# Seams of a two-sequence encoder block: input tile first, setup behind the first norm, first norms of the next sequence and first FFN weights moved forward

**Profile.** One profiled execution on the slowest core, in us unless ns is written; L12 is line 12 of the kernel. 1 busy time (PEld: TensorE's weight loads), 2 busy tenths in 40 slices (PEclk: granted clock), 3 DMA queues, 4 the chain that ended last, 5 costly groups with the idle time before them and its releaser, 6 DMA issues.

```text
span 3118.1 us, 58537 instructions; the slowest of 8 cores (3096.2 to 3118.1 us)
## 1 busy us (share of the span) xinstructions
PE 2870.2 (92%) x20944; PEld 1597.5 (51%) x20944; DVE 1324.3 (42%) x2381; ACT 1286.1 (41%) x1753; POOL 572.9 (18%) x946
## 2 busy tenths in 40 slices
PE   4899989889998999999968999898899989999998
PEld 3345445555444448448443555455544444584583
DVE  5655435544335121222767553455543352212237
ACT  4255567885223110221452555688842231102124
POOL 4510011221102110111356000112211021101113
PEclk9999999999999999999989999999999999999999
DMA  7332320021334775565354223212014256846732
GB/s 174 75 81 53 70 30 25 29 40 13 36 39 125 92 96 74 69 86 84 126 154 101 69 49 60 40 29 40 15 13 47 60 124 78 106 61 72 99 54 108
DMA packets 262457, 218.25 MB, mean 70 GB/s; under 512 B 65570, under 2 KB 235554, under 8 KB 262180
## 3 DMA queue, kind: packets, MB, share of 16 engines
q0 software_dynamic: 230240, 113.00, 29.2%
q1 hardware_dynamic: 31940, 101.52, 10.0%
HBM read 290.77 MB, written 33.55 MB: 104 GB/s over the span
## 4 chain that ended last, share of the span: by engine, by line
PE 78%; DVE 8%; issue 4%; ACT 4%; DMA 3%; POOL 2%; SPq 1%; DVEq 0%; ACTq 0%; POOLq 0%
PE ps L469 57%; PE ps L711 7%; PE ps L686 4%; PE ps L636 3%; ACT pt L949 2%; PE ps L658 2%; DMA tkr<-rope_tok 1%; PE ps L591 1%; PE ps L457 1%; ACT pt L947 1%; DVE rtmp L1130 1%; PE ps L513 1%; DVE odf L1231 1%; DVE onm L1233 1%; DVE onm L1217 1%
## 5 line engine op out<-in xcount | busy, mean ns | idle before, releaser
L469 PE MATMUL ps<-h2T,wslot 128*128 128x512 bf16 x2816 | 616.9, 381 | 28.8 <-DMA wslot<-w_ffn_up 28.8
L949 ACT ACTIVATE pt<-ps 128x1024 bf16<-128x1024 f32 (+1 forms) x576 | 528.2, 980 | 119.5 <-PE ps L686 118.4
L469 PEld LDWEIGHTS ps<-h2T,wslot 128*128 128x128 bf16 x2816 | 275.4, 98 | 357.4 <-issue 34.6
L469 PE MATMUL ps<-hT,wslot 128*128 128x512 bf16 x1792 | 414.1, 380 | 4.4 <-DVE QT L1143 3.8
L947 ACT ACTIVATE pt<-ps 128x1024 bf16<-128x1024 f32 (+1 forms) x320 | 275.9, 894 | 228.4 <-PE ps L636 179.6
L991 ACT ACTIVATE sg<-ps 128x512 f32<-128x512 f32 x176 | 105.1, 597 | 635.6 <-PE ps L469 635.6
L711 PE MATMUL ps<-V,pt 128*128 128x129 bf16 x4352 | 332.9, 225 | 5.4 <-POOL pt L1527 4.3
L1299 DVE TENSOR_TENSOR hid<-ps,sg 128x512 bf16<-128x512 f32 x176 | 121.6, 691 | 452.6 <-PE ps L469 435.4
L469 PE MATMUL ps<-wslot,hid 128*128 128x256 bf16 x2816 | 309.7, 273 | 0.0
L711 PEld LDWEIGHTS ps<-V,pt 128*128 128x128 bf16 x4352 | 255.2, 100 | 101.9 <-issue 95.5
L469 PEld LDWEIGHTS ps<-wslot,hid 128*128 128x128 bf16 x2816 | 275.1, 98 | 32.5
(11 more groups left out here) (155 smaller groups left out, 3354.8 us busy)
## 6 DMA issues: line engine op xcount, KB each, us to landing
wslot<-w_ffn_gate POOLq DMA_DIRECT2D x44, 512.0 KB, 6.9
wslot<-w_ffn_up POOLq DMA_DIRECT2D x44, 512.0 KB, 9.6
wslot<-w_ffn_down POOLq DMA_DIRECT2D x16, 1408.0 KB, 12.5
xsA<-x SPq DMA_DIRECT2D x32, 512.0 KB, 8.3
xsD<-x SPq DMA_DIRECT2D x32, 512.0 KB, 3.6
y<-ys SPq DMA_DIRECT2D x32, 512.0 KB, 2.6
scr<-stg SPq DMA_DIRECT2D x24, 512.0 KB, 2.9
rtab<-rope_tabs SPq DMA_DIRECT2D x32, 256.0 KB, 4.0
```

The costliest lines, as they stand in the source:

```text
L469: ins = e.matmul(out, lhsT=lh, rhs=rh, start=i == 0, stop=i == n - 1)
L949: e.activation(out=p[:].rearrange("p (m q) -> p m q", m=2)[:, :, 0:w], in_=pair(r).rearrange("p (m q) -> p m q", m=2)[:, :, 0:w], func=AF.Exp,
```

**Timings so far.**

| | before |
|---|---|
| time, median of 3 runs | 3121.15 us (3119.69 to 3123.0) |
| the profiled execution's own time | 3119.67 us |
| span of its slowest core (core 7) | 3118.1 us |
| spans of the 8 cores | 3096.2 to 3118.1 us |
| granted TensorE clock, mean of core 7 | 0.978 |
| PE busy | 2870.2 us (92%) |
| DVE / ACT / POOL busy | 1324.3 / 1286.1 / 572.9 us |
| 0 to 10 us: PE busy, DMA share, GB/s | 0.00 us, 0.55, 69 |
| 10 to 20 us | 0.00 us, 0.99, 195 |
| 20 to 30 us | 2.83 us, 0.98, 231 |
| 30 to 40 us | 5.33 us, 0.97, 212 |
| 40 to 60 us (clock 0.79) | 14.44 us, 1.04, 244 |
| 80 to 100 us | 17.57 us, 0.01, 2 |
| 1560 to 1580 us (clock 0.77) | 6.71 us, 0.59, 159 |
| 1580 to 1600 us (clock 0.72) | 12.48 us, 1.09, 265 |

**Computes.**

```python
h = rmsnorm(x, attn_norm)                      # x: (16, 2048, 1024) f32
proj = h @ w_in                                # diff q,k,v | c_q, c_kv, k_rope | gates A, B
od = rmsnorm(diff_attention(rope(dq), rope(dk), dv, lam), diff_subln) * (1 - lam_init)
q  = rmsnorm(cq, q_norm) @ w_uq                # latent attention, 8 heads
kv = rmsnorm(ckv, kv_norm) @ w_ukv
om = mla_attention(q_nope, rope(q_rope), k_nope, rope(k_r), v)
merged = sigmoid(ga + b0) * (od @ w_o_diff) + sigmoid(gb + b1) * (om @ w_o_mla)
x = x + merged @ w_out
h = rmsnorm(x, ffn_norm)
x = x + (silu(h @ w_ffn_gate) * (h @ w_ffn_up)) @ w_ffn_down      # 2816 hidden
gate = sigmoid(rmsnorm(x, ple_norm) @ w_ple_gate + b_ple_gate)
x = x + (p @ w_ple) * gate
return rmsnorm(x, final_norm)
```

**Modification.** Four things are rearranged; no arithmetic is added or left out.

1. At the start SyncE issues x tile 0, `ident` (with a semaphore of its own) and `gbcA` first, then x tiles 1 to 5, `lgb` and `tkr`, and only then the other constants. The setup on DVE (bias row, `lam`) and the exponential on ACT come after stage `al` of sequence 0, and PE waits for the constants and the bias row ahead of stage `r`.
2. On POOL the 1/rms of x tiles 0 and 1 of sequence 0 comes between the load of `w_lat` and the loads for `mla` and `r0`.
3. For sequence 1 the squares of x tiles 0 and 1, their 1/rms and the first `hnA` come before the last tile's work of stage `g` of sequence 0; x tiles 4 and 5 are loaded ahead of the last store of y.
4. The first gate/up weights of the FFN are loaded ahead of the 1/rms of the FFN norm (stage `d`) rather than behind them.

```diff
@@ -237,6 +237,7 @@
         back = [sem("back%d" % i) for i in range(13)]
         wfull = [sem("wfull%d" % i) for i in range(3)]
         d_const = sem("d_const")
+        d_ident = sem("d_ident")
         d_gbc = sem("d_gbc")
         d_xsA = [sem("d_xsA%d" % i) for i in range(6)]
         d_lgb = sem("d_lgb")
@@ -835,10 +836,12 @@
                 for nh in range(2):
                     w_last[("pg", s, nh)] = B.at[("pl", s, NT - 1, nh)][:2]
 
-            e.wait_ge(d_const, 128)
-            e.wait_ge(c_dve, 3)
+            e.wait_ge(d_ident, 16)
             for s in range(nseq):
                 pe_al(s)
+                if s == 0:
+                    e.wait_ge(d_const, 112)
+                    e.wait_ge(c_dve, 3)
                 pe_r(s)
                 pe_mla(s)
                 pe_diff(s)
@@ -890,8 +893,9 @@
                 e.activation(out=junkA[:], in_=xsA[t % 6][:], func=AF.Square, accum_out=nstat[:, c:c + 1]).then_inc(n_sq, 1)
 
             def act_al(s):
-                square_a(s, 0)
-                square_a(s, 1)
+                if s == 0:
+                    square_a(s, 0)
+                    square_a(s, 1)
                 for i in range(NT + 4):
                     if 2 <= i < NT + 2:
                         t = i - 2
@@ -1011,6 +1015,9 @@
                             if n >= 3:
                                 gone(("pl", s, (n - 3) // 2, (n - 3) % 2))
                             e.activation(out=g2[n % 3][:], in_=bk(b), func=AF.Sigmoid).then_inc(back[b], 1)
+                    if t == NT and s + 1 < nseq:
+                        square_a(s + 1, 0)
+                        square_a(s + 1, 1)
                     if t == 0:
                         norm_out("G", s, 14, h2T)
                     if t > 0:
@@ -1024,11 +1031,11 @@
                         e.activation(out=junkG[:], in_=x1[:, t - 1, :], func=AF.Square,
                                      accum_out=stat[:, c:c + 1]).then_inc(q_sq, 1)
 
-            e.wait_ge(c_lam, 1)
-            e.activation(out=lsm[:, 2:4], in_=lsm[:, 0:2], func=AF.Exp).then_inc(as_, 1)
-            own += 1
             for s in range(nseq):
                 act_al(s)
+                if s == 0:
+                    e.wait_ge(c_lam, 1)
+                    e.activation(out=lsm[:, 2:4], in_=lsm[:, 0:2], func=AF.Exp).then_inc(as_, 1)
                 act_attn(s)
                 act_c(s)
                 act_norm(s, "E", h2T, 2, NT - 2)
@@ -1072,8 +1079,9 @@
                               in_=ptr_bf.rearrange("p (c t) -> p c t", c=8)).then_inc(back[b], 1)
 
             def dve_al(s):
-                e.wait_ge(d_gbc, 16 * (2 * s + 1))
-                normed(s, "A", 0)
+                if s == 0:
+                    e.wait_ge(d_gbc, 16)
+                    normed(s, "A", 0)
                 if s:
                     e.wait_ge(q_y, s * NT)
                 chain(e.memset(ltm[0][:, 672:768], 0.0))
@@ -1363,24 +1371,32 @@
                         final(t - 2)
                 add(NT - 1, 1)
                 final(NT - 2)
+                if s + 1 < nseq:
+                    e.wait_ge(d_gbc, 16 * (2 * s + 3))
+                    normed(s + 1, "A", 0)
                 final(NT - 1)
 
             e.memset(ones[:], 1.0).then_inc(c_dve, 1)
             e.memset(mhalf[:], -0.5).then_inc(c_dve, 1)
-            chain(e.memset(brow[:], 0.0))
-            e.wait_ge(d_const, 128)
-            e.tensor_copy(out=brow[0:1, :], in_=btmp[0:1, :])
-            chain(e.tensor_copy(out=bhi[32:33, :], in_=btmp[32:33, :]))
-            e.tensor_tensor(out=brow[32:33, :], in0=btmp[32:33, :], in1=bhi[32:33, :],
-                            op=ALU.subtract).then_inc(c_dve, 1)
-            e.tensor_tensor(out=lprod[:, 0, :], in0=lamt[:, 0, :], in1=lamt[:, 1, :], op=ALU.mult)
-            chain(e.tensor_tensor(out=lprod[:, 1, :], in0=lamt[:, 2, :], in1=lamt[:, 3, :], op=ALU.mult))
-            e.tensor_reduce(out=lsm[:, 0:2], in_=lprod[:], axis=AX.X, op=ALU.add).then_inc(c_lam, 1)
-            e.wait_ge(as_, 1)
-            chain(e.tensor_tensor(out=lsm[:, 4:5], in0=lsm[:, 3:4], in1=lsm[:, 2:3], op=ALU.subtract))
-            chain(e.tensor_scalar(out=lsm[:, 5:6], in0=lsm[:, 4:5], scalar1=-LAM_INIT, scalar2=None, op0=ALU.add))
+
+            def dve_setup():
+                chain(e.memset(brow[:], 0.0))
+                e.wait_ge(d_const, 112)
+                e.tensor_copy(out=brow[0:1, :], in_=btmp[0:1, :])
+                chain(e.tensor_copy(out=bhi[32:33, :], in_=btmp[32:33, :]))
+                e.tensor_tensor(out=brow[32:33, :], in0=btmp[32:33, :], in1=bhi[32:33, :],
+                                op=ALU.subtract).then_inc(c_dve, 1)
+                e.tensor_tensor(out=lprod[:, 0, :], in0=lamt[:, 0, :], in1=lamt[:, 1, :], op=ALU.mult)
+                chain(e.tensor_tensor(out=lprod[:, 1, :], in0=lamt[:, 2, :], in1=lamt[:, 3, :], op=ALU.mult))
+                e.tensor_reduce(out=lsm[:, 0:2], in_=lprod[:], axis=AX.X, op=ALU.add).then_inc(c_lam, 1)
+                e.wait_ge(as_, 1)
+                chain(e.tensor_tensor(out=lsm[:, 4:5], in0=lsm[:, 3:4], in1=lsm[:, 2:3], op=ALU.subtract))
+                chain(e.tensor_scalar(out=lsm[:, 5:6], in0=lsm[:, 4:5], scalar1=-LAM_INIT, scalar2=None, op0=ALU.add))
+
             for s in range(nseq):
                 dve_al(s)
+                if s == 0:
+                    dve_setup()
                 dve_r(s)
                 dve_mla(s)
                 dve_diff(s)
@@ -1420,14 +1436,12 @@
                     T = (s * 3 + NORM[st]) * NT + t
                     rstd_of(nstat, 4 * (T % 16), n_sq, T + 1, n_rstd)
 
+            def of_x(s, t):
+                T = s * 3 * NT + t
+                rstd_of(nstat, 4 * (T % 16), n_sq, T + 1, n_rstd)
+
             def pool_al(s):
-                def of_x(t):
-                    T = s * 3 * NT + t
-                    rstd_of(nstat, 4 * (T % 16), n_sq, T + 1, n_rstd)
-
                 nonlocal own
-                of_x(0)
-                of_x(1)
                 for i in range(NT + 2):
                     if i >= 2:
                         t = i - 2
@@ -1444,7 +1458,7 @@
                         e.tensor_tensor(out=ltm[t % 2][:, 640:672], in0=kra[t % 2][:], in1=krb[t % 2][:],
                                         op=ALU.add).then_inc(l_kr, 1)
                     if i + 2 < NT:
-                        of_x(i + 2)
+                        of_x(s, i + 2)
 
             def gone(key):
                 b, _, n = B.at[key]
@@ -1480,6 +1494,9 @@
                 wqn, wkn, wv = w_mla(s)
                 if s == 0:
                     load(("lat", s), (parts(("lat", s), (8, 672))[0], wview(w_lat_d)))
+                if s == 0:
+                    of_x(s, 0)
+                    of_x(s, 1)
                 load(("mla", s), (wqn, wview(w_uqn_d)), (wkn, wview(w_kn_d)), (wv, wview(w_v_d)))
                 wr, wrq, wrk = parts(("r0", s), (3, 256), (8, 256), (8, 256))
                 load(("r0", s), (wr, wview(w_uqr_d)), (wrq, wview(w_qc_d)[:, :, 0:256]), (wrk, wview(w_kc_d)[:, :, 0:256]))
@@ -1535,6 +1552,13 @@
                     load_c(j)
                 for nh in range(2):
                     load(("wo", s, nh), (parts(("wo", s, nh), (8, 512))[0], wview(w_out_d)[:, :, nh * 512:(nh + 1) * 512]))
+
+                def load_gu(half, fb):
+                    wg, wu = w_gu(s, half, fb)
+                    fs = slice(fb * 256, (fb + 1) * 256)
+                    load(("gu", s, half, fb), (wg, wview(w_g_d)[:, :, fs]), (wu, wview(w_u_d)[:, :, fs]))
+
+                load_gu(0, 0)
                 pool_norm(s, "E")
                 wdv = w_d_d.rearrange("(f p) n -> p f n", p=128)
 
@@ -1550,9 +1574,8 @@
 
                 for half in range(2):
                     for fb in range(11):
-                        wg, wu = w_gu(s, half, fb)
-                        fs = slice(fb * 256, (fb + 1) * 256)
-                        load(("gu", s, half, fb), (wg, wview(w_g_d)[:, :, fs]), (wu, wview(w_u_d)[:, :, fs]))
+                        if (half, fb) != (0, 0):
+                            load_gu(half, fb)
                         if half == 0 and fb in P_AT:
                             load_p(P_AT.index(fb))
                         if half == 1 and fb >= 4:
@@ -1572,6 +1595,9 @@
                     load(("lat", s + 1), (parts(("lat", s + 1), (8, 672))[0], wview(w_lat_d)))
                 for t in range(NT):
                     T = s * NT + t
+                    if t == NT - 1 and s + 1 < nseq:
+                        of_x(s + 1, 0)
+                        of_x(s + 1, 1)
                     rstd_of(stat, 4 * (T % 16), q_sq, T + 1, q_rstd)
 
 
@@ -1583,13 +1609,6 @@
             def filled(key):
                 b, n, _ = B.at[key]
                 e.wait_ge(full[b], n)
-
-            for out, src in ((ident, ident_d), (vecs, vecs_d)):
-                e.dma_start(out=out[:], in_=src).then_inc(d_const, 16)
-            for i in range(4):
```

(26 more changed lines are left out.)

**Estimate beforehand.** The matmul engine was taken to bound the kernel except at three idle seams; 28 us (FFN entry) + 6 (middle) + 3 (start) + about 1 (clock) gave 38 us off, so 3083 us, range 3070 to 3096.

**After the run.** The edit saved 0.84% of the run time.

The changed kernel takes 0.9916 of the time before (95% interval 0.9887 to 0.9945), which is 3095 us against 3121.15 us: 26 us faster, between 17 and 35. The two undisturbed runs took 3096.48 and 3093.62 us; the chip gave the cores of one die a lower clock in some of the other runs, before and after, and the comparison leaves those out. In the profiled execution the slowest core's span fell from 3118.1 to 3094.9 us.

A forecast was written before the change was run, and what follows sets the result against it.

The forecast's parts named there:

- The FFN term: FFN entry, once per sequence: loading gate/up weights ahead of the norms removes PE's two waits, 28 us off.
- the clock term: Matmuls that no longer follow an idle stretch at a lower clock: about 1 us off.
- how the kernel could come out slower: Stages d and al: early gate/up weights delay w_out and residual tiles, late latent weights stall, setup adds; 3130 us, chance 0.02.
- The middle term: Start of sequence 1: first hnA about 7 us earlier, rope table with 1 MB less competing; 6 us off.
- The start term: Kernel start: about 6 us kept from 13 us earlier first work, 3 us given back for setup; net 3 us.

**Why the prediction's direction and range held, and which of its terms were mis-sized.**

**Main cause.** The kernel is 26 us faster (ratio 0.9916, interval 0.9887 to 0.9945) because the first gate/up weights of the FFN are loaded ahead of the 16 norms. With that load alone moved the kernel took 0.9918 of the time before (0.9898 to 0.9938); with all the other moves kept and this one undone it took 0.9997 (0.9975 to 1.0019). The prediction, 3083 us with a range of 3070 to 3096 us, added up 28 us for the FFN, 6 us for the middle, 3 us for the start and 1 us for the clock. The measured 3095 us is 12 us above it and inside the range by one microsecond, less than its own uncertainty of about 9 us: that the range held is partly luck. The direction and the largest term rest on the right mechanism. Each of the three terms for waits was too large, and the one for the clock was too small.

**The FFN term (28 us for two sequences).** The forecast moved the load ahead of the norms and took off the whole wait for it. The mechanism was right: the two waits of the matmul engine for `w_ffn_up`, 28.8 us in sum, are gone. But part came back inside stage d. On core 7, sequence 0, the stretch from the first to the last `w_out` matmul grew from 65.80 to 70.55 us; the gap to the first FFN matmul fell from 16.57 to 0.66 us; the first gate/up block took 16.24 instead of 17.89 us. Together -12.8 us; in sequence 1 it is -10.7 us. Median over the cores: -9.2 and -10.2 us, of which the faster block, the clock term below, is about 2 us each time. What grew is the wait for `hnE`, from 5.2 to 12.4 us on core 7 (18.1 us on core 6).

The cause: the 2 MB of weights are requested in the same microseconds as the first residual tiles. In the change the first `xsD` tile reached its reader 11.0 us after its issue, against 6.4 us before (937.47 to 943.88), so DVE began late, and the norms of the first tiles, whose transposes stand between the `w_out` matmuls in PE's order, held PE up. With the load issued after the fourth norm instead, the wait for `hnE` fell to 5.4 us and the kernel took 0.9889 of before (0.9869 to 0.9909); in its profile the cores ended 7.4 us earlier than in the change's. The prediction named a delay of the residual tiles, in its sentence on how the kernel could come out slower, but gave it no place in the sum. What the sum left out is that, two tiles into the `w_out` matmuls, PE's program has the transposes that need the norm of tile 0.

The Trainium skill, "DMA: Bandwidth & Descriptors", section "Queues, rings and completion order", states that each DMA engine takes turns between the queues it has work for, a packet at a time. By that rule an early load on POOL's queue slows a load on SyncE's queue although it cannot stand in front of it, and the trace agrees: issued just ahead of the first residual tile the weights took 10.1 and 15.7 us to land and that tile 10.5 us; with the weights issued after the sixth residual tile, the weights took 6.8 and 12.3 us and the first tile 5.9 us.

**The middle term (6 us).** The first transposes of sequence 1 did come 6.4 us earlier, close to the 7 us forecast. The forecast took 6 us off because the rope table would land earlier by the megabyte of x tiles moved out ahead of it, and this step failed. Its issue stands in SyncE's program behind the last store of y, and that store waits for the last final norm, which did not move forward: the table was issued 11.5 us after the last matmul of sequence 0 before, 11.6 us after (medians over the cores). Its first reader came 27.3 and 26.3 us after that matmul. In the changed kernel, core 7, the waits in the middle:

```profile
1555.79 0.62 SPq L1662 DMA_DIRECT2D tkr<-rope_tok  x1
...
1570.49 0.19 DVE L1101 TENSOR_TENSOR kra<-ps,tkr 128x32 f32<-128x32 f32 x1 [10.61 <-DMA tkr<-rope_tok]
...
1572.18 1.01 PE L484 MATMUL ps<-ident_s,hnA 128*128 128x128 bf16 x8 [8.18 <-DVE hnA L1071]
```

DVE waits 10.61 us for the table instead of 8.4 us: most of what the first norm gained is waited out at the next gate. The last matmul of stage g to the first of stage r took 95.3 us before and 95.2 us after on core 7; over the cores it became 1.0 us shorter in the median (from 3.8 us shorter to 3.5 us longer), as much as the table gained. That the stage-r weights, loaded at the same time, hold the table back was tested and is not so: with that load moved into stage al the kernel took 0.9910 of before and the table's reader came at 25.7 us. How much an earlier issue of the table would give stays open. In stage g its memory overlaps only scratch of the gate's norm and the first two tiles of that norm's output, all of it last used at the second tile; it is the latent gains, issued just ahead of the table, that overlap the final norm's gain. So the table could perhaps be issued before the last store of y, and this was not tried.

**The start term (3 us net).** The first transposes came 15.2 us earlier on core 7 (25.96 to 10.75 us), and the table landed earlier too. But the latent weights `w_lat` had landed in 23.4 us before and took 29.6 us now, so the first latent matmul, which needs them, came at 31.84 instead of 28.99 us. The forecast's sum went by the table as the last gate before the regular pace; held-back latent weights it named only as a way to a slower kernel. The table's first reader on core 7:

```profile
37.63 0.19 DVE L1101 TENSOR_TENSOR kra<-ps,tkr 128x32 f32<-128x32 f32 x1 [15.85 <-ACT junkL L911]
```

It came at 37.63 us instead of 42.64 us, 5 us earlier and close to the 6 us taken; it is no longer the table that ends the wait, but the square on ACT of the first latent tile. The setup then took those 5 us back, where the forecast had 3 us. Changed kernel, core 7, ahead of stage r:

```profile
105.17 4.08 POOL L1507 MEMSET KT<- 32x2048 bf16 x2 [2.59 <-DVE krT L1114]
105.32 0.91 DVE L1383 MEMSET brow<- 128x1024 bf16 x1 [0.28 <-issue]
...
106.41 1.10 DVE L1385 CAST brow<-btmp 1x1024 bf16<-1x1024 f32 x1 [0.17 <-DVE brow L1383]
107.52 2.28 DVE L1386 CAST bhi<-btmp 1x1024 bf16<-1x1024 f32 x1
...
109.90 1.22 DVE L1387 TENSOR_TENSOR brow<-btmp,bhi 1x1024 bf16<-1x1024 f32 x1
...
111.79 2.72 PE L535 MATMUL ps<-odT,wslot 128*128 128x512 bf16 x6 [5.61 <-DVE brow L1387]
```

PE waits 5.61 us for the bias row. The forecast added 0.7 us for each cast; they took 1.10 and 2.28 us, beside POOL's clearing of `KT`, where they stood alone before. It took for given that PE must wait there: the edit puts the wait ahead of stage r, but no matmul reads `brow` before stage g. A wait at that first reader was not tried. Stage r began 1.7 us later than before, the first MLA score 3.1 us earlier (medians over the cores). Part of that last gain is no work of the seam: with the FFN load alone moved, which touches nothing in this stretch, it was 1.9 us earlier in that profile too.

**The clock term (1 us).** It was right in kind and too small. Before, PE stood idle from about 1002 to 1018 us on core 7, at a granted clock of 0.50 (1.2 of 2.4 GHz) in 1005 to 1015 us and 0.69 in 1015 to 1025 us; in the changed kernel, without the idle stretch, it was 1.00 from 1005 to 1025 us. The first gate/up block took 1.65 us less in sequence 0 and 2.5 us less in sequence 1, 4.2 us in sum.

**What to carry to other kernels.**

Price an earlier start by the last gate that the stage passes, and list every gate: here the first norm, the latent weights and the rope table had to come, and moving one gained little while another came when it did. A load moved ahead of a wait is worth the wait less what it takes from the loads issued beside it: issue it in the first quiet stretch after the urgent ones, not at the first moment its buffer is free. Setup work moved off the start must land in a gap of its engine, not between two stages where the bottleneck waits for it, and the wait for it belongs at its first reader.

**What the hardware showed that was not expected.**

Two casts of one partition by 1024 elements on DVE took 0.68 us each in the kernel before and 1.10 and 2.28 us while POOL was clearing `KT`, a buffer in the same memory, in two instructions. The times look like turns of whole instructions: on core 7 the casts ended at 107.51 and 109.80 us, each 0.55 us after one of the clearings (106.96 and 109.25 us), and the second clearing took 2.34 us instead of 1.79 us. All eight cores show the same durations within 0.01 us. DVE's own clearing of `brow`, also beside POOL, took 0.91 us in both kernels. No run changed this overlap alone. The Trainium skill, "GPSIMD Engine Reference", section "1. Specifications", lists the SBUF interfaces of GpSimd as shared with VectorE, in contention with some of its instructions. The trace agrees for the casts; the subtraction behind them took 1.22 us in both kernels, but it came after POOL had ended its clearing and so shows nothing of this.
